# Banded attention in units of half the tokens of both heads, two units in flight

### Which function is being tuned?

```python
s = jnp.einsum('bnqkgd,bnlkd->bnkgql', qb, kb).astype(f32) * (Dh ** -0.5)
s = s - slopes[:, :, None, None] * dist
s = jnp.where(valid[None, :, None, None, None, :], s, -jnp.inf)
mx = jnp.maximum(jnp.max(s, axis=-1, keepdims=True), sink)
p = jnp.exp(s - mx)
p = p / (jnp.sum(p, axis=-1, keepdims=True) + jnp.exp(sink - mx))
o = jnp.einsum('bnkgql,bnlkd->bnqkgd', p.astype(vb.dtype), vb)
```

### What does the change do?

A unit becomes one half of the tokens (two tiles) of both heads. The scores of the two heads alternate between the two row halves and go to one bank each. Scores are made two units ahead, behind the transposes; the bias of the next unit stands before this unit's division on VectorE, and its exponentials before this unit's copy on ScalarE. The bias, the negated maximum and the sink's exponential become two instructions each, one for each head. The output is made after every unit.

```diff
             def sw_scores(n):
-                u, e = n // QPB, n % QPB
-                rows = slice(SW_DIM * e, SW_DIM * (e + 1))
+                u, half = n // 2, n % 2
                 pe.wait_ge(S.sw_q, u + 1)
                 if due(n):
-                    pe.wait_ge(S.sw_s, n)
-                for t in range(NT):
-                    mm = nc.tensor.matmul(bank[:, D[t // 2], (t % 2) * 256:(t % 2) * 256 + WIN],
-                                          ws[rows, 3, t * P:(t + 1) * P], kwin[rows, u // 4, t * P:t * P + WIN],
-                                          start=True, stop=True)
+                    pe.wait_ge(S.sw_s, QPB * n)
+                for i in range(HT):
+                    t = HT * half + i
+                    for e in range(QPB):
+                        rows = slice(SW_DIM * e, SW_DIM * (e + 1))
+                        mm = nc.tensor.matmul(bank[:, D[e], i * 256:i * 256 + WIN], ws[rows, 3, t * P:(t + 1) * P],
+                                              kwin[rows, u // 4, t * P:t * P + WIN], start=True, stop=True)
                 mm.then_inc(S.sw_sc, 1)
 
             def sw_transposes(n):
-                e = n % QPB
+                half = n % 2
                 pe.wait_ge(S.sw_p, n + 1)
                 if due(n):
                     pe.wait_ge(S.sw_pt, n)
-                for t in range(NT):
-                    mm = nc.tensor.transpose(bank[:, D[3], t * P:(t + 1) * P], swp(e)[:, t, P:2 * P], sq(IDENT))
-                    if t:
-                        mm = nc.tensor.transpose(bank[:, D[2], t * P:(t + 1) * P], swp(e)[:, t, 0:P], sq(IDENT))
+                for i in range(HT):
+                    for e in range(QPB):
+                        at = slice((QPB * i + e) * P, (QPB * i + e + 1) * P)
+                        mm = nc.tensor.transpose(bank[:, D[3], at], swp(half)[:, HT * e + i, P:2 * P], sq(IDENT))
+                        if half or i:
+                            mm = nc.tensor.transpose(bank[:, D[2], at], swp(half)[:, HT * e + i, 0:P], sq(IDENT))
                 mm.then_inc(S.sw_tr, 1)
 
-            def sw_output(u):
-                pe.wait_ge(S.sw_pt, QPB * (u + 1))
-
-                if due(u):
+            def sw_output(n):
+                u, half = n // 2, n % 2
+                pe.wait_ge(S.sw_pt, n + 1)
+
+                if due(u) and not half:
                     pe.wait_ge(S.sw_o_lo, u)
                 v_of = slice(u // 4 * SW_DIM, (u // 4 + 1) * SW_DIM)
-                for t in range(NT):
+                for i in range(HT):
+                    t = HT * half + i
                     for e in range(QPB):
                         mm = nc.tensor.matmul(bank[SW_DIM * e:SW_DIM * (e + 1), D[5], t * P:(t + 1) * P],
-                                              tt(V_T, t)[:, v_of], tt(PT_OWN[e], t), start=True, stop=(t == 0))
+                                              tt(V_T, t)[:, v_of], tt(PT_OWN[half], QPB * i + e),
+                                              start=True, stop=(t == 0))
                     if t:
                         for e in range(QPB):
                             mm = nc.tensor.matmul(bank[SW_DIM * e:SW_DIM * (e + 1), D[5], t * P:(t + 1) * P],
-                                                  tt(V_T, t - 1)[:, v_of], tt(PT_PREV[e], t),
+                                                  tt(V_T, t - 1)[:, v_of], tt(PT_PREV[half], QPB * i + e),
                                                   start=False, stop=True)
                 mm.then_inc(S.sw_o, 1)
 
@@ -1142,18 +1151,21 @@
             pe.wait_ge(S.kv_done, 6)
             pe.wait_ge(S.kv_dup, 32)
             sw_scores(0)
-            FILL = ((0, 1, 4), (4, 5, KT))
-            for n in range(SW_HEADS):
-                u, e = n // QPB, n % QPB
-                if n + 1 < SW_HEADS:
-                    sw_scores(n + 1)
-                if e == 0 and u + 1 < SW_U:
-                    sw_sums(u + 1)
-                sw_project(u + 2, range(FILL[e][0], FILL[e][1]))
+            FILL = ((4, 5, KT), (0, 1, 4))
+            sw_project(2, range(0, 4))
+            sw_sums(1)
+            sw_scores(1)
+            for n in range(SW_N):
+                u, half = n // 2, n % 2
+                ahead = (n + 1) // 2 + 2
+                sw_project(ahead, range(FILL[half][0], FILL[half][1]))
                 sw_transposes(n)
-                sw_project(u + 2, range(FILL[e][1], FILL[e][2]))
-                if e == 1:
-                    sw_output(u)
+                if n + 2 < SW_N:
+                    sw_scores(n + 2)
+                if half and u + 2 < SW_U:
+                    sw_sums(u + 2)
+                sw_project(ahead, range(FILL[half][1], FILL[half][2]))
+                sw_output(n)
             mem_attention(1)
 
             pe.wait_ge(S.mq_lo, 2 * MEM_HEADS)
@@ -1573,44 +1585,47 @@
             sw_square(1)
 
             def sw_exp(n):
-                e = n % QPB
-                act.wait_ge(S.sw_nm, n + 1)
-                for t in range(NT):
-                    a(swp(e)[:, t, SW_DIM:], swp(e)[:, t, SW_DIM:], ACT.Exp,
-                      bias=st[:, 36 + 4 * e + t:37 + 4 * e + t], accum_out=st[:, 44 + 4 * e + t:45 + 4 * e + t]
-                      ).then_inc(S.sw_exp, 1)
-
-                a(st[:, 52 + 4 * e:56 + 4 * e], st[:, 36 + 4 * e:40 + 4 * e], ACT.Exp,
-                  bias=col("sinks", n)).then_inc(S.sw_exp, 1)
+                u, half = n // 2, n % 2
+                act.wait_ge(S.sw_nm, QPB * (n + 1))
+                for i in range(NT):
+                    a(swp(half)[:, i, SW_DIM:], swp(half)[:, i, SW_DIM:], ACT.Exp,
+                      bias=st[:, 36 + 4 * half + i:37 + 4 * half + i],
+                      accum_out=st[:, 44 + 4 * half + i:45 + 4 * half + i]).then_inc(S.sw_exp, 1)
+
+                for e in range(QPB):
+                    own = 4 * half + HT * e
+                    a(st[:, 52 + own:52 + own + HT], st[:, 36 + own:36 + own + HT], ACT.Exp,
+                      bias=col("sinks", QPB * u + e)).then_inc(S.sw_exp, 1)
 
             def sw_turned_copy(n):
                 act.wait_ge(S.sw_tr, n + 1)
-                if due(n // QPB):
-                    act.wait_ge(S.sw_o, n // QPB)
-                a(pt_both(n % QPB), sw_turned(), ACT.Copy).then_inc(S.sw_pt, 1)
+                if due(n - 1):
+                    act.wait_ge(S.sw_o, n - 1)
+                a(pt_both(n % 2), sw_turned(n % 2), ACT.Copy).then_inc(S.sw_pt, 1)
 
             def sw_o_upper(u):
-                act.wait_ge(S.sw_o, u + 1)
+                act.wait_ge(S.sw_o, 2 * (u + 1))
                 a(act_hi[:, u, :], psum(D[5]), ACT.Copy).then_inc(S.sw_o_hi, 1)
 
             sw_exp(0)
-            for n in range(SW_HEADS):
-                u, e = n // QPB, n % QPB
-                if e == 0:
-                    if u > 0:
-                        sw_o_upper(u - 1)
-                    if u + 1 < SW_U:
-                        sw_rstd_q(u + 1)
-                else:
-                    upper(0, BLOCK0["swq"] + u + 4)
-                sw_turned_copy(n)
-                if n + 1 < SW_HEADS:
+            sw_rstd_q(1)
+            for n in range(SW_N):
+                u, half = n // 2, n % 2
+                if n + 1 < SW_N:
                     sw_exp(n + 1)
-                if e == 1:
+                if half:
                     if u + 2 < SW_U:
                         sw_square(u + 2)
                     elif u + 2 == SW_U:
                         mem_square(1, 0)
+                    sw_turned_copy(n)
+                    if u + 2 < SW_U:
+                        sw_rstd_q(u + 2)
+                else:
+                    if u > 0:
+                        sw_o_upper(u - 1)
+                    sw_turned_copy(n)
+                    upper(0, BLOCK0["swq"] + u + 4)
             sw_o_upper(SW_U - 1)
 
             mem_attention(1)
@@ -2028,36 +2043,40 @@
             sw_normed(0)
             dve.wait_ge(S.dist_loaded, 16)
             dve.wait_ge(S.kv_dup, 32)
-            for e in range(QPB):
-                V.memset(swp(e)[:, :, 0:SW_DIM], 0.0).then_inc(S.kv_done, 1)
+            for half in range(2):
+                V.memset(swp(half)[:, :, 0:SW_DIM], 0.0).then_inc(S.kv_done, 1)
             sw_raw(1)
 
             def sw_biased(n):
-                e = n % QPB
+                u, half = n // 2, n % 2
+                tiles = slice(HT * half, HT * (half + 1))
+                top, neg = st[:, 24 + 4 * half:28 + 4 * half], st[:, 36 + 4 * half:40 + 4 * half]
                 dve.wait_ge(S.sw_sc, n + 1)
                 if due(n - 1):
                     dve.wait_ge(S.sw_tr, n - 1)
-                scores = bank[:, D[0]:D[1] + 1, :].rearrange("p a (b c) -> p (a b) c", b=2)
-                stt(swp(e)[:, :, SW_DIM:], distance, col("nslope", n), scores[:, :, 0:WIN],
-                    ALU.mult, ALU.add).then_inc(S.sw_s, 1)
-                dve.wait_ge(S.sw_s, n + 1)
```

(54 more changed lines are left out.)

### What did one profiled run look like?

One profiled execution on the slowest core, in us unless ns is written; L12 is line 12 of the kernel. 1 busy time (PEld: TensorE's weight loads), 2 busy tenths in 40 slices (PEclk: granted clock), 3 DMA queues, 4 the chain that ended last, 5 costly groups with the idle time before them and its releaser, 6 DMA issues.

```text
span 1548.2 us, 23430 instructions
## 1 busy us (share of the span) xinstructions
PE 1503.3 (97%) x8956; PEld 1212.6 (78%) x8956; DVE 581.3 (38%) x1058; ACT 613.2 (40%) x1020; POOL 559.7 (36%) x270
## 2 busy tenths in 40 slices
PE   6889999999999999999999999999999999999998
PEld 6867777777776788888888887777778888888887
DVE  3345666666664322221122224665432222022210
ACT  5634545444454433322223334675533323223221
POOL 4523221232212444444444343111244344444342
PEclk9999999999999999999999999999999999999999
DMA  6312111111101232223332232111123232332232
GB/s 240 121 57 80 42 33 50 55 55 42 52 12 42 63 121 98 93 83 100 103 109 90 70 123 93 36 39 32 41 83 117 100 97 81 115 103 83 90 87 80
DMA packets 39227, 124.36 MB, mean 80 GB/s; under 512 B 4192, under 2 KB 5472, under 8 KB 39136
## 3 DMA queue, kind: packets, MB, share of 16 engines
q1 hardware_dynamic: 38976, 122.81, 24.7%
q10 hardware_dynamic: 160, 0.26, 0.1%
HBM read 120.70 MB, written 2.10 MB: 79 GB/s over the span
## 4 chain that ended last, share of the span: by engine, by line
PE 93%; DVE 3%; ACT 2%; issue 1%; DMA 0%; POOL 0%; SPq 0%; DVEq 0%; ACTq 0%
PE bank L599 74%; PE bank L778 2%; ACT ws L1167 2%; PE bank L796 2%; PE bank L1101 1%; PE bank L799 1%; DVE act_lo L1632 1%; PE bank L968 1%; PE bank L927 1%; DVE ws L1635 1%; PE bank L1125 1%; PE bank L761 1%; PE bank L611 1%; PE bank L919 1%; PE bank L957 1%
## 5 line engine op out<-in xcount | busy, mean ns | idle before, releaser
L546 POOL TENSOR_TENSOR w_lo<-w_raw,w_hi 128x1024 fp32r<-128x1024 f32 (+1 forms) x250 | 539.6, 2174 | 825.3 <-ACT w_hi L1167 825.3
L599 PE MATMUL bank<-act_hi,w_hi 128*128 128x512 f32 (+1 forms) x1776 | 710.7, 400 | 6.7 <-DVE act_lo L1632 2.7
L599 PE MATMUL bank<-act_hi,w_lo 128*128 128x512 f32 (+1 forms) x1776 | 681.2, 384 | 0.0
L599 PE MATMUL bank<-act_lo,w_hi 128*128 128x512 f32 (+1 forms) x1776 | 680.2, 383 | 0.0
L599 PEld LDWEIGHTS bank<-act_hi,w_hi 128*128 128x128 f32 x1776 | 336.1, 189 | 77.7 <-issue 11.3
L599 PEld LDWEIGHTS bank<-act_hi,w_lo 128*128 128x128 f32 x1776 | 335.7, 189 | 66.0
L599 PEld LDWEIGHTS bank<-act_lo,w_hi 128*128 128x128 f32 x1776 | 336.2, 189 | 62.5 <-issue 5.5
L1167 ACT ACTIVATE w_hi<-w_raw 128x1024 fp32r<-128x1024 f32 (+1 forms) x250 | 230.5, 953 | 88.4 <-PE bank L599 86.3
L1626 DVE TENSOR_TENSOR ws<-bank,ws 128x512 f32<-128x512 f32 x110 | 75.8, 690 | 337.3 <-PE bank L599 327.3
L1167 ACT ACTIVATE ws<-ws 128x512 f32<-128x512 f32 (+2 forms) x121 | 78.4, 650 | 147.8 <-DVE ws L1626 108.7
L1931 DVE TENSOR_TENSOR xT<-xT,bank 128x512 f32<-128x512 f32 (+1 forms) x48 | 33.0, 688 | 256.6 <-PE bank L599 256.6
(11 more groups left out here) (168 smaller groups left out, 1213.2 us busy)
## 6 DMA issues: line engine op xcount, KB each, us to landing
w_raw<-w_stream SPq DMA_DIRECT2D x154, 512.0 KB, 3.2
w_raw<-w_out SPq DMA_DIRECT2D x32, 384.0 KB, 3.1
w_raw<-w_down SPq DMA_DIRECT2D x32, 384.0 KB, 3.1
w_raw<-w_down SPq DMA_DIRECT2D x32, 320.0 KB, 3.2
ws<-x_in SPq DMA_DIRECT2D x1, 2048.0 KB, 8.6
ws<-mem_in SPq DMA_DIRECT2D x2, 512.0 KB, 4.7
out<-ws SPq DMA_DIRECT2D x1, 1024.0 KB, 4.2
out<-ws SPq DMA_DIRECT2D x1, 768.0 KB, 3.7
```

What stands on the lines that cost most here:

```text
L546: nc.gpsimd.tensor_tensor(w_lo[:, s, 0:width * P], w_raw[:, s, 0:width * P], w_hi[:, s, 0:width * P].bitcast(F32), ALU.subtract).then_inc( ...
L599: mm = nc.tensor.matmul(acc, wt[:, c % RING, wsl], at[:, act0(k0 + k), off:off + n], start=(start and k == 0 and m == 0), stop=(stop and k ...
```

### How fast was the old version?

| what | before |
|---|---|
| median of three runs | 1549.68 us (1548.9 to 1550.24) |
| profiled execution, its time | 1550.04 us |
| its span in the trace | 1548.2 us |
| TensorE busy | 1503.3 us (97%) |
| VectorE busy | 581.3 us (38%) |
| ScalarE busy | 613.2 us (40%) |
| the attention stage, 966 to 1065 us: TensorE / VectorE / ScalarE busy | 96.22 / 67.87 / 67.25 of 99 us |
| TensorE in 1064 to 1072 us | busy 5.14 of 8 us |

### Faster or slower?

New time over old: 1.0048, so close to no change.

| what | before | after |
|---|---|---|
| median, runs side by side | 1549.30 us (6 runs) | 1556.62 us (6 runs, 1554.54 to 1559.48) |
| ratio after / before | | 1.0048 (95% interval 1.0037 to 1.0058) |
| profiled execution, its time / span | 1550.04 / 1548.2 us | 1559.14 / 1557.3 us |
| TensorE busy in 1000 to 1060 us | 60.00 of 60 us | 53.91 of 60 us |

The changed kernel is slower by 7.3 us, 0.5%. TensorE's granted clock is the same over the run (0.991 and 0.992), but not in the stage, as the next view shows.

What follows compares the result with a forecast made beforehand. The prediction took the serial chain through VectorE to set the pace, with TensorE close behind; +1.5, about +3 and about -3.5 us were summed as +1, and 1551.5 us was forecast with overlapping scores likeliest, range 1545.5 to 1560.

Steps and rivals of the forecast that it cites:

- the case that the scores of the two row halves do not overlap: Scores of alternating row halves run one after another: 0.65 us more in each of some 14 rounds, +8 us.
- the sum: Whole kernel: steady pairs, late start and shorter end added up to +1 us, +8 more if the row halves do not overlap.
- +1.5: Steady part: 13.3 us a pair of units against 13.10 before, +1.5 us over seven pairs.
- +3: Start of the stage: first transposes about 3 us later, because the second scores stand behind half a projection.
- -3.5: End of the stage: last normalisation falls away, last divisions lie 2.4 us apart, last output half as long, about -3.5 us.
- +8: Scores: added to the total if the row halves do not overlap, 0.65 us more in each of some 14 rounds.
- Before, the chain and TensorE are nearly even: Stage before the change: VectorE's serial chain takes 13.10 us for a pair of heads, TensorE's own work about 12.8.
- the new chain: Changed stage: transposes, scores, two biases, maximum, two negations, normalisation, division; 13.3 us a pair against TensorE's 12.1.
- The wait of 0.21 us: Kernel before: TensorE's wait for the chain ahead of the transposes, only 0.21 us, giving its own work as about 12.8.
- Two negations 0.45 us: VectorE, each round of the changed stage: the two small negations together take 0.45 us.
- a round of 6.6 to 6.7 us: Changed steady part: one unit's pass from transposes to division with hand-overs, 6.6 to 6.7 us, 13.3 a pair.
- The strongest way to the other side: Steady part: negations and half-sized biases cost less, round falls to TensorE's 6.05 us, 1 us a pair gained, 1543 to 1545 us.

### Why the prediction came out right in range and low in size

The main cause of the measured loss of 7.3 us is a stall that the plan of the stage does not show. (A unit is half of the tokens of two heads, a pair of units is one tile of queries.) In every second unit of the steady part of the changed kernel, six of sixteen in all, VectorE's small negation (two numbers for each partition, 0.23 us by itself) starts while GpSimd is splitting the next projection weights, and stands still until the split ends: 1.23 us instead of 0.23. It lies on the serial chain that sets the pace, so each of these pairs takes 14.0 instead of 13.0 us. With the copy that feeds the split moved to another place in ScalarE's order, and nothing else changed, no negation was longer than 0.23 us, the pair was 12.97 us, and the kernel took 1549.75 us instead of 1556.62. The six held negations make 6 of the 6.9 us between the two; in the trace of that run the clock at the end of the stage was higher, too (1.00 against 0.72). The second cause is the start: TensorE stood still for 3.66 us before the first transposes and then ran at the lower clock for some 5 us. With nothing changed but the first division put ahead of the second bias the kernel took 1553.33 us, with both edits 1546.11.

The time falls in the forecast range of 1545.5 to 1560 us, but 5 us above the forecast of 1551.5. That it falls in the range is in part luck. The range reached so high for the case that the scores of the two row halves do not overlap; they did overlap, and the loss came from the stall, which the sum did not hold, and from a start that cost more than the sum gave it. The sum itself is loose: its terms (+1.5, +3, -3.5) give 1550.7 from 1549.68, not 1551.5, and its +8 for scores that do not overlap, 0.65 us in each of 14 rounds, comes to 9. Point by point:

- **Before, the chain and TensorE are nearly even; TensorE's own work falls from 12.8 to 12.1 us a pair, and the new chain sets the pace.** Right in part. The wait of 0.21 us from which the 12.8 was worked out stands in the first pair alone. In the steady part before, no row shows a wait and TensorE was busy 14.00 of 14 us, so its own work was close to the whole 13.10. In the changed kernel it waits 1.52 us for the division in one unit of each pair and goes through its own work without a wait in the other. Its own work is thus about 12.4 us: the fall of 0.7 was right, the level 0.3 too low.
- **The scores of the two row halves overlap, 0.9 us for eight.** Right: 0.92 against 1.56 us. The Trainium skill says in "TensorEngine Tiling (Array Packing)", Key Properties, that different tiles of the array can load weights and multiply in parallel; the trace agrees, with a gain of 1.7 times for these eight.
- **Two negations 0.45 us; a round of 6.6 to 6.7 us, 13.3 a pair, +1.5 us over seven pairs.** This step failed. The negations took 0.36 us in one unit and 1.36 in the other, the pair 14.0, and the six steady pairs cost 5.3 us. The sum has no term for what runs on GpSimd beside the negation. Without the stall the pair is 12.97 us, under both the forecast and the 13.10 of before, so the rest was put 0.3 us a pair too high.
- **The first transposes come about 3 us later, because the second scores stand behind half a projection.** Right in size, 2.7 us; the reason is only part of it. With the scores left where they are and VectorE's first division put ahead of the second bias, the first transposes came 0.2 us earlier than before: the order on VectorE decided. The forecast also stopped at the first transposes. The second were 5.6 us late. From the first to the second took 8.55 us at the lower clock; the same work at the full clock takes 6.84 in the steady part, and took 7.68 with the division put ahead. So the lower clock (0.83 and 0.92 in the first two stretches of 14 us, before 1.00) cost 0.9 to 1.7 us, an estimate from these three, and the rest is the new spacing of the units, an even 6.84 and 7.15 us where it was 5.27 and 7.83.
- **The end gives back about 3.5 us.** Right, 3.4 us, but the forecast had no term for the clock, which was low there in both traces (0.79 and 0.72). With the weight split moved, where it stayed at 1.00, the end gave back 5.1.
- **The strongest way to the other side is that the small negations cost less than given, 1543 to 1545 us.** The negations cost more, not less, though this names the very term that decided. Without the two losses the kernel took 1546.11 us, near the size, but not by that way: the pair was 13.0 us, not 12.1, and the gain over the kernel before came from the end of the stage.

The stall could have been read before. In the kernel before, the one negation of a unit took 0.23 us in one head and 0.33 in the next; the long one started 0.3 us before GpSimd's split of 2.63 us ended, and ended with it (994.34 + 0.33 us, against 992.01 + 2.63):

```profile
992.01 2.63 POOL L546 TENSOR_TENSOR w_lo<-w_raw,w_hi 128x1024 fp32r<-128x1024 f32 x1 [10.47 <-ACT w_hi L1167]
...
994.34 0.33 DVE L2049 TENSOR_SCALAR st<-st,cols 128x4 f32<-128x4 f32 x1
```

The change kept the split behind the copy of the transposed probabilities and moved the negation into its middle. The Trainium skill describes this in "SBUF — State Buffer", Who interferes with whom: a VectorE operation in a two-port mode, which `tensor_scalar` can enter, and GpSimd share a port pair that the first to start keeps for its whole instruction. The traces agree in the ends: held negations ended at 1011.2 us in the changed kernel, 994.7 in the kernel before and 1026.1 in the kernel with the scores put ahead of the transposes, the splits at 1011.2, 994.6 and 1026.1. In which mode the negation ran no trace shows. The maximum over 768 elements, which ran under the same splits, took 0.95 us with or without one.

### What carries over to other kernels?

When work is reordered, look not only at which engine waits for which, but at what runs on GpSimd beside each small VectorE operation of the critical chain: an operation whose longest time is several times its median, and ends with a GpSimd instruction, is likely held by it, as the one here was (1225 against 226 ns). Moving the GpSimd work by a few microseconds can be worth more than the reordering. When a pipeline is made deeper, look at its first round by itself: with more put ahead of the first result, the engine that should stay busy may stand still (here 3.66 us, of which putting one division forward took back 2.9). Look for the gain by part of the stage as well: here, with both losses out, a steady pair took 13.0 us against 13.10, and the 4.2 us won came from the end.

### What was not expected of the hardware?

- An operation of 2 elements for each partition was held for 1.0 us in the changed kernel and 1.8 us where the scores were put ahead of the transposes, in both until a GpSimd operation of 2.4 us ended. The profile shows this as a long instruction and not as idle time.
- After TensorE had stood still for 3.66 us it ran at the lower clock for some 5 us: eight scores took 1.65 us instead of 0.92, and matmuls of 512 columns started 0.42 us apart instead of 0.23. After a wait of 0.75 us with the first division put ahead, and in the steady part after waits of 1.5 us, the clock stayed at 1.00.
- One wait's length does not tell it, though. At the end of the stage TensorE waited 0.57 and 1.43 us within 3 us, and the clock fell (0.72 in 1072 to 1085 us). With the split moved it waited 0.60 and 1.42 us there within 3 us, and the clock stayed at 1.00. What decided is open, and single executions of one kernel may differ by it.
